# Hybrid decoder trunk: smaller conv weight pieces, each with its own semaphore, and two pool differences inside the conv stage

**Profiler page.** One profiled execution on the slowest core, in us unless ns is written; L12 is line 12 of the kernel. 1 busy time (PEld: TensorE's weight loads), 2 busy tenths in 40 slices (PEclk: granted clock), 3 DMA queues, 4 the chain that ended last, 5 costly groups with the idle time before them and its releaser, 6 DMA issues.

```text
span 270.6 us, 4437 instructions; the slowest of 8 cores (266.2 to 270.6 us)
## 1 busy us (share of the span) xinstructions
PE 254.7 (94%) x1385; PEld 121.3 (45%) x1412; DVE 165.3 (61%) x273; ACT 105.1 (39%) x189; POOL 85.6 (32%) x107
## 2 busy tenths in 40 slices
PE   7969995999999999999999999999999999999990
PEld 2435553455554444444444444444444444444440
DVE  1861755367796934888757626888557326655574
ACT  2734321216443746254423344554333332222141
POOL 1778873002000288400001588000001882000011
PEclk9999999799999999999999999999999999999998
DMA  5999999999700498000001870000003300000015
GB/s 140 286 159 180 152 182 196 215 202 208 171 3 0 162 328 254 3 0 1 0 2 78 270 272 3 1 1 2 0 0 157 156 5 2 0 0 1 4 79 233
DMA packets 10121, 27.80 MB, mean 103 GB/s; under 512 B 2929, under 2 KB 4081, under 8 KB 9330
## 3 DMA queue, kind: packets, MB, share of 16 engines
q1 hardware_dynamic: 7842, 18.99, 21.1%
q0 software_dynamic: 2256, 8.52, 19.3%
HBM read 26.78 MB, written 9.24 MB: 133 GB/s over the span
## 4 chain that ended last, share of the span: by engine, by line
PE 84%; DMA 10%; DVE 2%; issue 1%; ACT 1%; DVEq 0%; POOLq 0%; POOL 0%; ACTq 0%
PE pP L401 55%; DMA w_in_bf<-w_in 10%; PE pO L442 10%; PE pP L442 10%; PE pP L355 3%; PE pT L377 2%; PE pP L348 1%; PE pW L411 1%; DVE xsb L681 0%; PE pO L366 0%; ACT junk L530 0%; PE pT L366 0%; DVE xt L775 0%; DVE sa L754 0%; DVE xt L767 0%
## 5 line engine op out<-in xcount | busy, mean ns | idle before, releaser
L401 PE MATMUL pP<-hT,w_in_bf 128*128 128x512 bf16 x747 | 172.3, 381 | 6.3 <-DMA w_in_bf<-w_in 5.3
L401 PEld LDWEIGHTS pP<-hT,w_in_bf 128*128 128x128 bf16 x768 | 73.8, 98 | 90.9 <-issue 7.2
L530 ACT ACTIVATE junk<-xt 128x1025 bf16<-128x1025 f32 (+1 forms) x33 | 34.9, 1059 | 42.7 <-DVE xt L767 37.4
L874 POOL TENSOR_TENSOR rh<-ssh,neghalf 128x1 f32<-128x1 f32 (+1 forms) x17 | 9.3, 549 | 106.9 <-ACT junk L530 105.8
L874 POOL TENSOR_TENSOR rx<-ssx,neghalf 128x1 f32<-128x1 f32 (+1 forms) x17 | 10.7, 631 | 63.3 <-ACT junk L530 63.3
L608 ACT ACTIVATE A<-cu_ext,consts_sb 128x512 f32<-128x512 f32 x16 | 11.6, 722 | 45.4 <-DVE cu_ext L736 42.9
L442 PE MATMUL pP<-w_out_bf,mix 128*128 128x512 bf16 x125 | 28.9, 379 | 0.2
L442 PE MATMUL pO<-w_out_bf,mix 128*128 128x512 bf16 x125 | 28.8, 379 | 0.2
L783 DVE SCALAR_TENSOR_TENSOR xt<-xt,rh,fgb 128x1024 f32<-128x1024 f32 (+1 forms) x16 | 22.7, 1419 | 3.9 <-POOL rh L874 3.9
L904 POOL TENSOR_TENSOR s2buf<-v_ext 128x526 f32<-128x526 f32 (+3 forms) x16 | 22.9, 1433 | 3.2 <-ACT v_ext L568 1.3
L747 DVE SCALAR_TENSOR_TENSOR A<-cu_ext,consts_sb,A 128x512 f32<-128x512 f32 x16 | 12.0, 751 | 14.9 <-ACT A L608 14.9
(11 more groups left out here) (88 smaller groups left out, 206.3 us busy)
## 6 DMA issues: line engine op xcount, KB each, us to landing
xt<-xp SPq DMA_DIRECT2D x16, 512.0 KB, 5.8
yp<-xt SPq DMA_DIRECT2D x15, 512.0 KB, 3.0
w_in_bf<-w_in POOLq DMA_DIRECT2D x4, 1024.0 KB, 30.7
w_out_bf<-w_out POOLq DMA_DIRECT2D x2, 1024.0 KB, 36.7
w_in_bf<-w_in POOLq DMA_DIRECT2D x4, 256.0 KB, 8.8
w_in_bf<-w_in POOLq DMA_DIRECT2D x2, 512.0 KB, 11.9
fgb<-fg SPq DMA_DIRECT2D x1, 512.0 KB, 29.1
yp<-xt SPq DMA_DIRECT2D x2, 256.0 KB, 2.1
```

The source lines that it names most:

```text
L401: ins = t.matmul(bank[:, 0:n], lhsT=w_in[:, off + kc * width:off + kc * width + 128], rhs=hT_of(b)[:, kc, 0:n], start=(kc == 0), stop=(kc ...
L530: t.activation(out=junk[0:m, 0:D + 1], in_=with_eps(gs), func=AF.Square, scale=1.0 / ROOT_D, accum_out=dst[0:m, gs:gs + 1]).then_inc(a_sq. ...
L874: t.tensor_tensor(out=dst[0:m, gs:gs + 1], in0=src[0:m, gs:gs + 1], in1=neghalf[0:m, :], op=ALU.pow).then_inc(done.up(gs), 1)
```

**Timings so far.**

| what | value |
|---|---|
| time, median of 3 runs | 271.0 us (270.15 to 271.95) |
| the profiled execution: its time, span of its slowest core (core 4) | 272.19 us, 270.6 us |
| TensorE busy in the span of core 4 | 254.7 us (94%) |
| VectorE, ScalarE, GpSimd busy | 165.3, 105.1, 85.6 us |
| core 4: start of the pool map in conv stages j = 0, 1, 2, 3 | 36.97, 48.81, 57.68, 65.74 us |
| core 4: granted TensorE clock from 45 to 55 us | 0.83 (1.00 from 35 to 45 and from 55 to 65 us) |
| core 4: eight 128x512 matmuls at 41.10 us | 1.89 us |
| wait for the conv weights of j = 1: core 4, core 0, core 5 | 2.78, 2.81, 0.19 us |
| start of the output projection: core 4, core 0, core 5 | 71.83, 69.73, 67.38 us |
| DMA share of core 4 from 30 to 40, 40 to 50, 50 to 60, 60 to 70 us | 0.99, 1.01, 1.00, 1.03 |

**Task.**

```python
h = rmsnorm(x, norm_g)
b_g, c_g, u, z_a, v, z_b = split(h @ w_in)               # 1024 -> 6 x 512
y_a = b_g * conv3(c_g * u) * silu(z_a)                    # causal, 3 taps per channel
pooled = trailing_sum(v, w) / min(pos, w) - v             # 4 groups of 128 channels
y_b = (pooled @ pool_w[group]) * pool_scale * silu(z_b)
y = rmsnorm(x + concat(y_a, y_b) @ w_out, final_g)
```

**Change tried.** The four conv pieces become eight: u and c of one j, then za and b of the same j, each with a semaphore. The waits of the x loads on SyncE follow the new numbers. On GpSimd the window sums of group 3 stand between the issues of pieces 10 and 11. The pool map's weights come from an array that is already laid out by partition. On VectorE the pool differences of groups 1 and 0 of block 0 stand behind the conv stages j = 0 and j = 1, where all four stood ahead of the conv stages.

```diff
--- before.py
+++ after.py
@@ -26,8 +26,7 @@
 NXS = 8
 
 W_PIECES = [[(COL_V + 128 * g, 128)] for g in GS_DOWN] + [[(COL_ZB + 256, 256)], [(COL_ZB, 256)]] + [
-    [(COL_U + 128 * j, 128), (COL_C + 128 * j, 128), (COL_ZA + 128 * j, 128), (COL_B + 128 * j, 128)]
-    for j in range(4)]
+    [(col + 128 * j, 128), (col2 + 128 * j, 128)] for j in range(4) for col, col2 in ((COL_U, COL_C), (COL_ZA, COL_B))]
 
 
 def _w_in_layout():
@@ -106,7 +105,7 @@
     fg_d = din("fg", [128, D]).ap()
     win_d = din("w_in", [128, W_TOT]).ap()
     const_d = din("consts", [128, 16 + 8 * NS]).ap()
-    pw_d = din("pw", [4, 128, 128]).ap().rearrange("g c d -> c g d")
+    pw_d = din("pw", [128, 4 * 128]).ap()
     wout_d = din("w_out", [128, NKC * D]).ap()
     yp = dout("yp", [SEQ, D]).ap()
     ys_d = dout("ys", [NS * TPOS, D]).ap()
@@ -802,14 +801,16 @@
             normalise(16, 0)
             dve.wait_ge(m_const, 16)
             t.tensor_copy(out=cu_ext_s[:, :, 0:2 * NS], in_=sc).then_inc(d_sc.up("in"), 1)
-            for g in GS_DOWN:
-                pool_diff(0, g)
+            pool_diff(0, 3)
+            pool_diff(0, 2)
             for j in range(4):
                 pool_out(0, 3 - j, pW[:, :], (0, 3 - j))
                 times_c(0, j)
                 times_c(S, j)
                 conv(0, j)
                 conv(S, j)
+                if j < 2:
+                    pool_diff(0, 1 - j)
                 if j == 2:
                     for g in GS_DOWN:
                         pool_diff(S, g)
@@ -923,12 +924,15 @@
             w_piece(4)
             w_piece(5)
             w_piece(6)
-            t.dma_start(out=pw[:], in_=pw_d).then_inc(m_pw, 16)
+            w_piece(7)
+            t.dma_start(out=pw[:].rearrange("p g d -> p (g d)"), in_=pw_d).then_inc(m_pw, 16)
             rstd("x", 16)
-            w_piece(7)
-            w_piece(8)
-            w_piece(9)
-            for g in GS_DOWN:
+            for k in range(8, 11):
+                w_piece(k)
+            window_sums(0, 3)
+            for k in range(11, 14):
+                w_piece(k)
+            for g in (2, 1, 0):
                 window_sums(0, g)
             w_out_half(0)
             w_out_half(1)
@@ -975,10 +979,10 @@
                 load_x(gs)
             t.dma_start(out=consts[:], in_=const_d).then_inc(m_const, 16)
             t.dma_start(out=v_ext_s[:, :, 0:240], in_=sp_d).then_inc(m_sp, 16)
-            sp.wait_ge(m_w[6], 16)
+            sp.wait_ge(m_w[7], 16)
             load_x(4)
             load_x(5)
-            sp.wait_ge(m_w[7], 16)
+            sp.wait_ge(m_w[9], 16)
             load_x(6)
             load_x(7)
             t.dma_start(out=fgb[:], in_=fg_d).then_inc(m_fg, 16)
@@ -1046,7 +1050,7 @@
     fg = np.ascontiguousarray(np.broadcast_to(np.asarray(final_g, f), (128, D)))
     cw = np.ascontiguousarray(np.asarray(conv_w, f)[0].T.reshape(4, 128, 3).transpose(1, 0, 2).reshape(128, 12))
     psc = np.ascontiguousarray(np.asarray(pool_scale, f)[0].reshape(4, 128).T)
-    pw = np.ascontiguousarray(np.asarray(pool_w, f)[0])
+    pw = np.ascontiguousarray(np.asarray(pool_w, f)[0].transpose(1, 0, 2).reshape(128, 4 * 128))
 
     if "nc" not in _NC_CACHE:
         _NC_CACHE["nc"] = build_program()
```

**Effect.** The kernel now needs 0.54% more time.

The changed kernel takes 272.59 us (median of 18 runs, 271.53 to 275.33) against 271.67 us before: a ratio of 1.0054, 95% interval 1.0033 to 1.0075. It is slower by half a per cent; 268.5 us was forecast. The ratio is not the quotient of the two medians (1.0034), as it is reckoned from the fast executions alone, without one of 317.11 us before.

A forecast was written before the change was run, and what follows sets the result against it. TensorE bounds the first block while weights arrive in time, with w_out's landing a floor. Core 4 falls about 3.5 us, leaving the slowest core about 267 us; plus 1.6 us between time and span gives 268.5 us, range 266.9 to 270.6.

The forecast's parts named there:

- a fixed floor: Before the output projection: first half of w_out, issued at 34.4, lands 32.9 us later, at 67.3; earlier arrival buys nothing.
- the sum: Whole kernel: core 4 falls by about 3.5 us, good cores stay at 266 to 267 us; time 268.5 us.
- The conv wait: First block, core 4: TensorE's 2.78 us wait for the second 2 MB conv piece goes; core 5 gains only some tenths.
- 5 us sooner was the estimate: First block: u and c in their own 1 MB transfer land some 5 us earlier, ahead of the need.
- The stalls of 0.3 and 0.9 us by VectorE: Conv stages: moved pool differences delay the product with c, which holds its bank; TensorE stalls 0.3 and 0.9 us.
- the 2.1 read from the kernel before: Between VectorE's conv stages: one of two moved pool differences takes 2.1 us, the other about 1.5 us.
- The prediction's slower case: VectorE's two stages overrun, ScalarE's gates come late, TensorE drops clock on every core: some 4 us more, 272.5 us.
- 1.5 us on core 4: First block, core 4: most of a clock loss of about 1.5 us after the conv wait goes with that wait.

**Why the prediction was wrong.**

**The main cause.** The kernel got slower because the first half of w_out now lands 3.2 us later (mean of the cores 66.84 us before, 70.05 after), and TensorE stands 1.3 to 4.5 us in front of the output projection on every core. It lands later because the 1 MB pieces halve the rows of the weight transfers from 8 to 4 KB (bf16), while the DMA engines alternate one weight packet with one packet of the x tiles and fgb: on core 5 from 46 to 57 us 208 against 207 packets carried 1.48 and 0.76 MB before, 325 against 324 carried 1.17 and 1.20 MB after. Three runs show it. The kernel before with nothing but the smaller pieces lost the same 0.54% (ratio 1.0054). The changed kernel with the 2 MB pieces put back ran at 0.9940 of the time before. And the changed kernel with its small pieces kept, but x tiles and fgb cut to rows of 2 KB, had w_out at 66.1 us again and ran at 0.9968, an interval that just reaches 1 (0.9935 to 1.0002). In the profiled execution one core was late from its start; without it the mean landing after is 69.5, still 2.7 us later.

**The step that failed.** The prediction named the right limit, the landing of w_out, and took it as a fixed floor: issued at 34.4, landed 32.9 us later, "getting there earlier buys nothing". That landing time was itself made by how the DMA engines were divided, and the change altered the division. The rows on hand said so: the DMA share was 0.99 to 1.03 from 30 to 70 us, and in such a stretch a transfer that comes sooner pushes another one back. It should have been asked which other transfers run in these 35 us, and whether their share stays. In place of a fixed 67.3 (core 4) the runs showed 70.05 (mean of the cores) with 1 MB pieces, 66.1 with the rows of the other queue cut as well, and 67.1 with fgb held back. So the cores that were good before did not stay at 266 to 267 us, as the sum had it: after, all spans are 267.4 us or more.

**The conv wait was removed, as predicted.** u and c of j = 1 landed at 39.3 on core 4 and 38.5 on core 5, where the 2 MB piece had landed at 45.9 and 43.0; 5 us sooner was the estimate. Core 4 lost its 2.8 us for that piece, and with it the lower clock (0.83 before and 1.00 after, from 45 to 55 us); no core waited for that stage's weights, and the longest wait on a later conv piece was 0.65 us. TensorE was ready for the output 1.3 us earlier on the mean of the cores (70.19 - 2.80 = 67.39 after, 68.70 before). All of it went into the wait for w_out. But the split was not needed for it: with the pool map's new layout alone the wait is gone as well.

**A term was left out.** The prediction does not mention the new layout of the pool map's weights. Loaded by partition (128 packets of 1 KB instead of 512 of 256 bytes), they alone make the kernel before 0.6% faster (ratio 0.9940, 268.67 us), as they stand in the weight queue ahead of the second conv piece. In the whole change this gain does not show: with the small pieces w_out lands at 70.05 us, about where it lands when the small pieces come without the new layout (69.8 us), and that moment starts the output projection. Why the layout brings the landing no further forward there stays open.

**The stalls of 0.3 and 0.9 us by VectorE did not come.** The two pool differences between the conv stages were said to hold a PSUM bank for TensorE. After the change the pool maps of the conv stages j = 0, 1, 2 start 8.05 to 8.06 us apart on all eight cores, the pace that the undisturbed stages had before. VectorE on core 5 after, the difference of group 1 behind the first conv stage:

```profile
44.71 0.69 DVE L703 SCALAR_TENSOR_TENSOR pooled<-s4buf,v_ext 128x512 bf16<-128x512 f32 x1
45.51 0.16 DVE L712 TENSOR_TENSOR tmpfix<-s4buf,invcnt 128x3 f32<-128x3 f32 x1
...
46.04 0.17 DVE L719 COPY v_ext<-v_ext 128x15 f32<-128x15 f32 x1
46.14 0.75 DVE L725 SCALAR_TENSOR_TENSOR mix<-pW,consts_sb,sbz 128x512 bf16<-128x512 f32 x1
46.81 0.68 DVE L735 TENSOR_TENSOR cu_ext<-pP,cu_ext 128x512 f32<-128x512 f32 x1
```

It takes 1.4 us to the next stage's first operation, not the 2.1 read from the kernel before, and the product with c (L735) is done at 47.49, long before TensorE begins the chunk four places later, at 52.32. The 2.1 us were too large a term: on core 4 before, they held an operation of 0.81 us (at 33.64) that takes 0.16 us here. Whether a longer overrun would stall TensorE no run shows.

**A number met for the wrong reason.** The prediction's slower case gave 272.5 us, next to the 272.59 measured. Its reason, VectorE holding up TensorE until every core loses clock, did not occur: the pool maps kept their pace. TensorE lost clock on four cores, behind the wait for w_out. That the numbers agree is luck.

**The clock.** That a long wait costs more than itself was in the sum, for the wait that went away (1.5 us on core 4; the starts of its pool maps before give 1.8, as 11.84 and 8.87 us stand where 8.06 is the pace, less the wait of 2.78). The new wait brought the same cost back on four cores: 5.25 to 5.30 us for sixteen matmuls that take 3.61, while the granted clock falls to 0.62 on core 3 (mean from 75 to 78 us).

**What to carry to other kernels.**

When the DMA engines are full, as here, a transfer's landing time is a share, not a constant: before splitting a transfer, look at the rows of the transfers that run beside it on the other queue, because shorter rows gave bytes away to it (from two in three to one in two). Splitting for an earlier first use helps only if the last thing in the queue can afford to come later; order what is not needed yet (here fgb, 0.5 MB, first used at 84 us) behind what is. And look for many small packets in the same queue first: here a new layout for 512 packets of 256 bytes took away the very wait that the split was made for, and won 0.6%, while no run showed a gain of the split.

**What the runs showed of the hardware.**

- While both had work, the two DMA queues alternated packet for packet whatever the packets' size: on core 5 from 46 to 57 us 208 and 207 (8 and 4 KB, before), 325 and 324 (4 and 4 KB, after), 380 and 380 (4 and 2 KB, with shorter rows in the other queue). From 50 to 58 us the two counts differ by at most 3% on every core, before, after and in every run but the one with fgb held back, where the x queue ran dry. Nothing gave a queue a share by its bytes or by the order of issue.
- A small VectorE operation of 128x3 (the tmpfix line) took 0.81 us at 33.64 us on core 4 before, while GpSimd worked on the window sums, and 0.16 us on core 5 after, with GpSimd idle. That GpSimd is the reason was not tried.
- The granted clock did not fall at every wait of the same length: behind 2.99 us of idle time core 5 ran its sixteen matmuls in 3.61 us, behind 3.03 us core 1 took 5.30, and behind 2.36 us core 6 took 5.30. With the smaller pieces alone, 1.96 us of idle time on core 1 was enough for 5.30. Before, eight matmuls took 2.57 us behind 2.78 us on core 4 and 1.89 behind 2.81 on core 0. What decides it was not tried.
